# Two weight tiles of the input projection split ahead of the norm's root and reciprocal

## The diff under test

Tiles 2 and 3 of the projection are split ahead of the root and of the reciprocal. From step 1 on, ScalarE splits tile c+3 where it split tile c+2, and VectorE reads the result of job c first and splits tile c+3 after it. The output tile 2, which was split in the middle of the attention, is therefore split at step 15, ahead of the attention. All tiles are made in the same order as before.

```diff
+def ahead_of(c):
+    return ("win", c + RING) if c + RING < WIN_CHUNKS else ("out", c + RING - WIN_CHUNKS)

 # ScalarE, in items(l)
-                    if n == FIRST_B // 2:
-                        make_hi(l, ("out", LEAD))
 # ScalarE, ahead of the projection's steps
+                for c in range(LEAD, RING + 1):
+                    make_hi(l, ("win", c))
                 root(l, N_WIN)
 # ScalarE, step c
-                    make_hi(l, ("win", c + LEAD) if c + LEAD < WIN_CHUNKS else ("out", c + LEAD - WIN_CHUNKS))
+                    if c > 0:
+                        make_hi(l, ahead_of(c))

 # VectorE, in items(l)
-                    if n == FIRST_B // 2:
-                        make_lo(l, ("out", LEAD))
 # VectorE, ahead of the projection's steps
+                for c in range(LEAD, RING + 1):
+                    make_lo(l, ("win", c))
                 reciprocal_root(l, N_WIN)
 # VectorE, step c
-                    make_lo(l, ("win", c + LEAD) if c + LEAD < WIN_CHUNKS else ("out", c + LEAD - WIN_CHUNKS))
                     dve.wait_ge(chunk_used, nth(chunk_used, l, USED_AT[("win", c)] + 1))
 ...
-                    nc.vector.tensor_tensor(halves(place), pair(slot), halves(rstd[:, :]), ALU.mult).then_inc(result_read, 1)
+                    if c in range(W_AQ, W_CK):
                         nc.vector.scalar_tensor_tensor(halves(place), pair(slot), QK_SCALE, halves(rstd[:, :]), ALU.mult, ALU.mult).then_inc(result_read, 1)
+                    else:
+                        nc.vector.tensor_tensor(halves(place), pair(slot), halves(rstd[:, :]), ALU.mult).then_inc(result_read, 1)
+                    if c > 0:
+                        make_lo(l, ahead_of(c))
```

More of the change, by code:

```diff
@@ L1640, in _ @@
                         continue
-                    make_lo(l, ("win", c + LEAD) if c + LEAD < WIN_CHUNKS else ("out", c + LEAD - WIN_CHUNKS))
                     dve.wait_ge(chunk_used, nth(chunk_used, l, USED_AT[("win", c)] + 1))
-                    if c in range(W_AQ, W_AQ + 2) or c in range(W_CQC, W_CQC + 2):
-                        place = aq[:, c - W_AQ, :] if c < W_CQC else cq[:, c - W_CQC, :]
+                    place = (zq[:, c - W_CQ, :] if c < W_CKV else ckv[:, c - W_CKV, 0:T] if c < W_KR else kr[:, 0:T] if c < W_AV
+                             else vt[:, c - W_AV, :] if c < W_AK else ak[:, c - W_AK, 0:T] if c < W_AQ else aq[:, c - W_AQ, :] if c < W_CQC
+                             else cq[:, c - W_CQC, :] if c < W_CK else ck[:, 0:T])
+                    if c in range(W_AQ, W_CK):
                         nc.vector.scalar_tensor_tensor(halves(place), pair(slot), QK_SCALE, halves(rstd[:, :]), ALU.mult, ALU.mult).then_inc(result_read, 1)
-                        continue
-                    place = (zq[:, c - W_CQ, :] if c < W_CKV else ckv[:, c - W_CKV, 0:T] if c < W_KR else kr[:, 0:T] if c < W_AV
-                             else vt[:, c - W_AV, :] if c < W_AK else ak[:, c - W_AK, 0:T] if c < W_AQ else ck[:, 0:T])
-                    nc.vector.tensor_tensor(halves(place), pair(slot), halves(rstd[:, :]), ALU.mult).then_inc(result_read, 1)
+                    else:
+                        nc.vector.tensor_tensor(halves(place), pair(slot), halves(rstd[:, :]), ALU.mult).then_inc(result_read, 1)
+                    if c > 0:
+                        make_lo(l, ahead_of(c))
                     if c == W_KR:
```

## The computation

```python
def rmsnorm(x, g):
    y = x * lax.rsqrt(jnp.mean(x * x, axis=-1, keepdims=True) + EPS)
    return y * g

def token_mix(x, ...):                      # x: 512 prompt + 32 sample frames, 1024 wide
    z = rmsnorm(x, g_mix) @ w_in            # w_in: 1024 x 2048 as laid out here
    a_q, a_k, a_v, b_cq, b_ckv, b_kr, c_q, c_k, c_v = jnp.split(z, IN_OFFSETS, axis=-1)
    ...                                     # band attention A, latent attention B, window attention C
    return x + o @ w_out, state
```

## Where the time went without the edit

| what | before |
|---|---|
| time, median of 3 runs | 2120.2 us (2117.62 to 2120.37) |
| the profiled execution: its span | 2117.7 us |
| TensorE matmul busy | 2036.7 us (96%) |
| VectorE busy | 1472.0 us (70%) |
| ScalarE busy | 975.1 us (46%) |
| GpSimd busy | 568.3 us (27%) |
| 407 to 424 us (layer 0, behind the norm's sum): TensorE busy, granted clock, DMA share | 9.00 of 17 us, 0.80, 0.94 |
| 424 to 505 us (the rest of the projection): the same | 81.00 of 81 us, 1.00, 0.31 |
| reciprocal of the norm's root (128x544), six of them | 3.55 us each |

### Its profile

The page is one execution under the profiler, slowest core; times in us unless marked ns, Lnnn a source line. Parts: engine busy times, 40 slices in busy tenths (PEclk is TensorE's granted clock), DMA queues, the critical chain, the costliest instruction groups (busy, mean ns, idle before and its releaser), DMA issues. The chain is left out here.

```text
span 2117.7 us, 42560 instructions
## 1 busy us (share of the span) xinstructions
PE 2036.7 (96%) x15834; PEld 1941.7 (92%) x15834; DVE 1472.0 (70%) x2559; ACT 975.1 (46%) x2046; POOL 568.3 (27%) x473
## 2 busy tenths in 40 slices
PE   7999999899999999999999999998999999999997
PEld 7999999898678899999989999998976789999997
DVE  7974995444756996697789659854456579848963
ACT  6551553224644653354455335532246456514542
POOL 2310430112432440232134024212023333303311
PEclk9999999999999999999999999999999999999999
DMA  3232224422000224223322412334310012332231
GB/s 138 100 139 100 100 99 152 162 104 86 11 21 31 80 99 160 81 100 119 120 74 105 150 71 101 138 117 174 107 46 11 31 41 100 119 130 85 98 147 63
DMA packets 58869, 206.88 MB, mean 98 GB/s; under 512 B 6808, under 2 KB 8728, under 8 KB 58200
## 3 DMA queue, kind: packets, MB, share of 16 engines
q1 hardware_dynamic: 51840, 186.80, 25.1%
q10 hardware_dynamic: 6884, 18.10, 2.2%
HBM read 198.06 MB, written 7.41 MB: 97 GB/s over the span
## 5 line engine op out<-in xcount | busy, mean ns | idle before, releaser
L1229 DVE SCALAR_TENSOR_TENSOR w_lo<-raw,w_hi 128x512 fp32r<-128x512 f32 (+2 forms) x306 | 335.4, 1100 | 189.3 <-ACT w_hi L691 188.9
L691 ACT ACTIVATE w_hi<-raw 128x512 fp32r<-128x512 f32 (+2 forms) x306 | 222.5, 733 | 215.2 <-PE banks L1710 178.9
L1734 PE MATMUL banks<-xg_hi,w_hi 128*128 128x272 f32 x1008 | 291.7, 289 | 8.0 <-DVE w_lo L1229 3.3
L1155 POOL TENSOR_TENSOR w_sum<-raw 128x512 f32<-128x512 f32 x84 | 119.4, 1421 | 667.6 <-PE banks L1734 343.2
L1734 PE MATMUL banks<-xg_hi,w_lo 128*128 128x272 f32 x1008 | 291.8, 289 | 0.0
L1734 PE MATMUL banks<-xg_lo,w_hi 128*128 128x272 f32 x1008 | 290.3, 288 | 0.0
L1734 PE MATMUL banks<-t_hi,v_hi 128*128 128x272 f32 x672 | 195.6, 291 | 10.2 <-ACT u L741 6.4
L1734 PEld LDWEIGHTS banks<-xg_hi,w_hi 128*128 128x128 f32 x1008 | 189.8, 188 | 10.8 <-DVE w_lo L1229 6.0
L1734 PE MATMUL banks<-t_hi,w_hi 128*128 128x272 f32 x672 | 194.3, 289 | 1.7 <-DVE t_lo L1258 1.5
L1734 PE MATMUL banks<-t_hi,w_lo 128*128 128x272 f32 x672 | 194.6, 290 | 0.0
L1734 PE MATMUL banks<-t_hi,v_lo 128*128 128x272 f32 x672 | 193.8, 288 | 0.0
(11 more groups left out here) (233 smaller groups left out, 5353.6 us busy)
## 6 DMA issues: line engine op xcount, KB each, us to landing
raw<-w_stream SPq DMA_DIRECT2D x352, 512.0 KB, 3.8
mla_quv<-w_mla ACTq DMA_DIRECT2D x2, 2048.0 KB, 10.9
bias<-bias_in ACTq DMA_DIRECT2D x2, 1698.5 KB, 6.7
x<-x_in ACTq DMA_DIRECT2D x4, 272.0 KB, 6.9
x<-x_in SPq DMA_DIRECT2D x4, 272.0 KB, 7.4
av_out<-vt ACTq DMA_DIRECT2D x2, 544.0 KB, 3.2
ak_out<-ak ACTq DMA_DIRECT2D x2, 544.0 KB, 4.1
ckv_out<-ckv ACTq DMA_DIRECT2D x2, 544.0 KB, 3.2
```

What stands on the lines that cost most here:

```text
L691: nc.scalar.activation(hi, from_, ACT.Copy).then_inc(hi_split, 1)
L1155: done = nc.gpsimd.tensor_tensor(total, a21, a22, ALU.add)
L1229: nc.vector.scalar_tensor_tensor(lo, from_, 1.0, hi.bitcast(f32), ALU.mult, ALU.subtract).then_inc(lo_split, 1)
L1734: done = mm(banks[:, bank, 0:HALF], w[:, wk], v[k], start=fresh and k == 0 and step == 0, stop=k == KD // 2 - 1 and step == 2, skip_group_ ...
```

## On the chip

Faster: a run takes 1.0% less time than it did.

| what | before | after |
|---|---|---|
| time, median | 2118.97 us (4 runs, 2117.62 to 2120.37) | 2098.86 us (4 runs, 2096.48 to 2099.60) |
| the profiled execution: its span | 2117.7 us | 2097.7 us |
| TensorE matmul busy | 2036.7 us | 2032.7 us |
| TensorE, from the norm's sum to the last value tile of the projection: layer 0, layer 1 | 98.87, 99.91 us | 89.56, 89.57 us |
| TensorE, from there to the first matmul of the second FFN: layer 0, layer 1 | 179.55, 176.34 us | 176.41, 177.69 us |

After against before is a ratio of 0.9897, with a 95% interval of 0.9885 to 0.9909. The time fell by about 1.0%.

The account below looks back on a forecast made before the run. TensorE, busy 96% of the span, was taken to set the time almost everywhere, except in its wait behind the norm's sum. Wait 15.8 + restart 2.8 - given back 1.6 = 17.0 us saved, giving 2103 us, between 2099 and 2109.

Parts of the forecast that it names:

- The main cause: Behind the norm's sum TensorE waits for tile 2's low part, 8.0 and 7.8 us; the whole 15.8 us goes.
- neither job 2 nor job 3 would wait: In the projection, job 2 starts at once after the sum; job 3 waits only for the root, within job 2's 6.1 us.
- The slow restart: After the wait, twelve matmuls took 2.87 us against 1.50 at full clock; 1.4 us a layer, 2.8 us saved.
- What was given back: Output tile 2's split at the attention's door costs about 1 us a layer, partly returned by the middle; 1.6 us net.
- the two mis-sized terms: Slow restart behind the norm's sum, 2.8 us gained; output tile 2's split at the attention's door, 1.6 us lost.
- The rival that would have ended slower: Displaced splits upset the attention's VectorE, ScalarE, GpSimd chains by over 9 us a layer, ending near 2126 us; slower: 0.02.

## Review

### Why the prediction was nearly right, and where it fell short

**The main cause was right.** Before the change TensorE stood idle for 8.00 us in layer 0 and 7.84 us in layer 1, behind the sum of the norm, because the next weight tile of the projection was split only behind the root and nine table loads on ScalarE and behind the 3.55 us reciprocal on VectorE. The change splits it ahead of these, in idle time of both engines, and after it TensorE has no wait there. Shown by experiment: with both splits put back behind root and reciprocal, and everything else of the change kept, the kernel took 2119.62 us against 2120.30 us for the kernel before on that chip, a ratio of 0.9996 (0.9986 to 1.0005), and the wait was back at 7.87 and 7.57 us. The new order of the later steps, read first and then split three ahead, thus carries none of it.

**Both tiles and both engines were needed.** The forecast had tile 3 split as soon as job 0 was done and the root finished while job 2 ran, so that neither job 2 nor job 3 would wait; both held. With tile 2 alone moved, the kernel took 2103.66 us, with new waits of 1.96 and 1.93 us for tile 3. With only ScalarE's half of each split moved, it took 2117.50 us: the low part then waited for the reciprocal, and 6.47 us of the wait were left in each layer. Freeing ScalarE's queue alone thus shortened the wait by only 1.4 us against the kernel with both splits put back (7.87 us), because the reciprocal in VectorE's queue then held the tile, and in that kernel it started 0.8 us later than before (last section). VectorE's half alone was not moved in any run; it needs the high part from ScalarE.

**The slow restart was right in kind and sized too low: 2.8 us forecast, 3.8 us measured.** Behind the wait of before, TensorE's granted clock was 0.50, the lower of its two levels (1.2 GHz of 2.4), and a pair of matmuls of 272 columns took about 0.455 us from start to start in place of 0.25 us. The Trainium skill, page "TensorE: Matmul & The Clock Gate", section "HAM oscillation — how this bites in real kernels", says that a wait for data lets the clock be throttled again, so that the next work starts cold; the trace agrees here, with 0.50 granted behind both waits. The forecast took layer 0's restart, 12 matmuls, for both layers. Layer 1's had 22, as its trace of before shows (start, duration, instructions; then a window's busy times, granted clock, DMA share, GB/s):

```profile
1457.54 0.82 PE L1710 MATMUL banks<-xg_hi,w_hi 128*128 128x272 f32 x2 [7.84 <-DVE w_lo L1229]
...
1462.63 0.42 PE L1710 MATMUL banks<-xg_hi,w_lo 128*128 128x272 f32 x2
```

```profile
1457.60:1462.00 4.40, 4.40 (x19) 4.40 (x20) 2.32 (x4) 1.70 (x2) 3.52 (x3) 0.50 1.07 442
```

From the norm's sum to the last value tile the gain is 9.31 us in layer 0 and 10.34 us in layer 1, and less the waits this leaves 1.31 and 2.50 us for the restarts. Reading layer 1's row as well would have found this.

**What was given back was the step that failed: 1.6 us of loss forecast, 0.3 us of gain measured.** The split of output tile 2 moved from the middle of the attention to its door. The forecast put 2.0 us for both layers on the door and took 0.4 us off for what the middle would return. The door costs 0.98 us in each layer, near the forecast. But the middle returned 1.15 us in each layer, 2.3 us in all: the split had stood there on VectorE ahead of the small reciprocals that GpSimd waited for before it made the low part of a query weight tile, and with the split went TensorE's wait on that low part. All these rows were in the trace of before:

```profile
542.77 1.22 DVE L1229 SCALAR_TENSOR_TENSOR w_lo<-raw,w_hi 128x1024 fp32r<-128x1024 f32 x1 [1.34 <-ACT w_hi L691]
...
544.27 0.21 DVE L1576 RECIPROCAL rinv<-rs 128x1 f32<-128x1 f32 x2
...
545.28 1.00 POOL L1208 TENSOR_TENSOR uq_lo<-mla_quv,uq_hi 128x384 fp32r<-128x384 f32 x1
...
546.42 0.37 PE L1964 MATMUL banks<-zq_hi,uq_hi 128*128 128x272 f32 x1 [1.15 <-POOL uq_lo L1208]
```

With this split alone put back, the 0.98 us wait vanished and 1.18 us came back on the query tile, in each layer; the kernel took 2100.40 us, which its time alone does not tell from the changed kernel's.

**The sum, from the two profiled runs.** Waits 15.8 us, restarts 3.8 us, the moved split 0.3 us, 0.2 us from before the first projection: 20.1 us. Stretches of half clock that came at other places in the two runs nearly cancel: 3.0 us less in layer 0's attention after, 1.5 us more at layer 1's first FFN and 1.5 us more in its attention. That leaves 20.1 us, and the spans differ by 20.0 us (2117.7 to 2097.7). That these stretches cancel is luck of the two runs. The forecast of 17.0 us was subtracted from a median of 2120.2 us. The kernel came out at 2098.86 us, 4.1 us below the forecast of 2103 us and 0.14 us below the low end of the range, 2099 us. Of the 4.1 us the two mis-sized terms make 2.9 us, and the median of before, which a fourth run lowered to 2118.97 us, 1.2 us. The four runs after spread over 3.1 us, so which side of 2099 us the median fell on may be chance; the 2.9 us stand in the traces.

**The rival that would have ended slower did not come.** It had the split at the attention's door upset the chains there by more than 9 us a layer. The door cost one wait of 0.98 us, and no further wait of the attention grew by more than 0.02 us.

### What to carry to other kernels

When an engine waits for a piece of work whose inputs have long been there, look at what stands ahead of it in each in-order queue that it passes, and move it ahead on all of them: here two engines held one tile, and moving it on one gave 0.16% where moving it on both gave 1.0%. When work is moved from one place to another, price both ends from the rows: the place that it leaves had a wait as long as the one that it makes. And read the same row in every layer, since the cost of a restart differed by a factor of nearly two.

### What the runs showed of the hardware that was not expected

In these traces the granted clock does not follow the length of the wait ahead of it. Before the change, 8.00 us of waiting was followed by 12 matmuls at half clock and 7.84 us by 22. In the run with tile 2 alone moved, waits of 1.96 and 1.93 us at the same place were followed by full clock in layer 0 and by some 16 matmuls at half clock in layer 1. A wait of 2.38 us at the first FFN of layer 1 stands in both traces; before, the clock stayed up behind it, and after the change it fell. Five windows show it (busy times, granted clock, DMA share, GB/s). First the kernel before: in the attention of layer 0, where the longest wait in the 13 us ahead was 0.7 us, behind the 2.38 us at layer 1's first FFN, and at the place of layer 1's attention where the clock fell after the change (the same matmuls start at 1609.46 us there):

```profile
587.90:591.00 3.10, 3.10 (x15) 3.08 (x14) 0.01 (x1) 0.50 (x3) 0.00 (x0) 0.50 0.02 5
...
1067.60:1070.60 3.00, 3.00 (x24) 3.00 (x25) 2.25 (x2) 1.18 (x2) 1.50 (x1) 1.00 0.00 0
1630.90:1632.70 1.80, 1.80 (x16) 1.75 (x15) 0.86 (x6) 1.16 (x5) 0.10 (x1) 1.00 0.00 0
```

Then the kernel after, at that FFN and in layer 1's attention:

```profile
1055.00:1058.00 3.00, 2.98 (x13) 3.00 (x14) 2.23 (x2) 1.20 (x2) 1.48 (x1) 0.52 0.00 0
1609.40:1611.20 1.80, 1.80 (x9) 1.75 (x8) 0.32 (x2) 0.85 (x4) 0.06 (x1) 0.50 0.00 0
```

Each such stretch costs 1.3 to 3 us, and some come in one run and not in another. Why one wait brings it and an equal one does not was not settled by these runs.

The load of the root's table (1.28 us) moved as well. Before, it ran at 397.14 us, hidden in ScalarE's idle time; with the copy of tile 3 ahead of the root, it started at 406.50 us, straight behind that copy, and put the root 1.87 us behind the start of the norm's sum in place of 1.12 us. In the kernel with tile 2 alone moved, where tile 3's copy stands behind the root again, the load ran at 398.57 us, hidden once more, and the root came 1.11 us behind the sum's start. The change hides the later root under job 2. In the kernel with only the high parts moved it lies on the path (the reciprocal starts 2.62 us behind the sum's start, before 1.86 us), and takes 0.8 us of what that move could bring.
